# An expert-choice mixture on one core: gathered tokens and inner activations transposed in 32x32 blocks by VectorE, with two counters for the additions

**Profiler page.** How to read it: one execution, slowest core, us unless ns; L and a number is a source line. 1 busy time by engine, 2 the same in 40 slices (tenths; PEclk the granted TensorE clock), 3 DMA queues, 4 the chain that set the end, 5 groups by cost and what they waited for, 6 DMA issues and landing times.

```text
span 1487.5 us, 24381 instructions
## 1 busy us (share of the span) xinstructions
PE 1391.6 (94%) x10824; PEld 759.4 (51%) x10824; DVE 481.9 (32%) x1097; ACT 246.9 (17%) x479; POOL 71.3 (5%) x63
## 2 busy tenths in 40 slices
PE   6999999998999999999999984999999999999991
PEld 2455555657888875555555442444444444444440
DVE  6222137546666641103003674111111111111115
ACT  4311123233322332100000022000010000000100
POOL 0000000000000000000000001111111111111110
PEclk9999999999999999999999996999999999999995
DMA  9822221410000001332022046899999999999974
GB/s 383 350 98 113 81 89 57 170 57 16 2 2 2 2 16 42 128 120 120 23 88 77 40 176 266 314 395 387 398 400 400 401 396 399 399 399 396 400 283 152
DMA packets 32027, 298.92 MB, mean 201 GB/s; under 512 B 3435, under 2 KB 7659, under 8 KB 15580
## 3 DMA queue, kind: packets, MB, share of 16 engines
q1 hardware_dynamic: 20876, 270.93, 45.2%
q0 software_dynamic: 7680, 17.11, 4.5%
q10 hardware_dynamic: 3408, 9.96, 1.7%
HBM read 280.69 MB, written 17.30 MB: 200 GB/s over the span
## 4 chain that ended last, share of the span: by engine, by line
PE 65%; DVE 4%; DMA 1%; issue 1%; ACT 0%; POOL 0%; DVEq 0%; POOLq 0%
PE bank L530 63%; PE bank L895 1%; PE bank L930 1%; DVE hbuf L1732 1%; DVE front L1586 0%; DVE hbuf L1869 0%; DVE stats L1867 0%; DMA front<-u_dram,misc 0%; DVE misc L1783 0%; DMA y_dram<-front,misc 0%; DMA hbuf<-y_dram 0%; PE bank L935 0%; PE bank L471 0%; DVE misc L1781 0%; DVE front L1784 0%
## 5 line engine op out<-in xcount | busy, mean ns | idle before, releaser
L530 PE MATMUL bank<-front,ring 128*128 128x512 f32 (+1 forms) x1736 | 487.7, 441 | 1.8 <-DVE front L1296 0.9
L530 PE MATMUL bank<-ring,front 128*32 128x256 f32 (+3 forms) x3312 | 426.9, 458 | 2.2 <-DVE front L1843 2.2
L530 PEld LDWEIGHTS bank<-front,ring 128*128 128x128 f32 (+1 forms) x1736 | 264.8, 190 | 228.1 <-issue 222.3
L530 PEld LDWEIGHTS bank<-ring,front 128*32 128x32 f32 (+3 forms) x3312 | 178.8, 124 | 248.3 <-issue 208.2
L530 PE MATMUL bank<-front 128*32 128x256 f32 (+3 forms) x2976 | 275.6, 354 | 4.4 <-DVE front L1646 2.4
L530 PEld LDWEIGHTS bank<-front 128*32 128x32 f32 (+3 forms) x2976 | 166.9, 140 | 107.1 <-issue 81.7
L1849 DVE TENSOR_TENSOR front<-bank,front 128x512 f32<-128x512 f32 x16 | 11.1, 692 | 274.8 <-PE bank L530 274.8
L1375 DVE SCALAR_TENSOR_TENSOR front<-bank,pk,front 128x511 f32<-128x511 f32 x64 | 32.2, 546 | 99.4 <-ACT front L1014 98.8
L1586 DVE COPY_PREDICATED front<-ck,bank 128x256 f32<-128x256 uint32 (+1 forms) x120 | 52.8, 443 | 25.4 <-PE bank L530 23.0
L1206 ACT ACTIVATE front<-bank 128x512 f32<-128x512 f32 x16 | 9.6, 597 | 273.3 <-PE bank L530 273.3
L1698 DVE TENSOR_TENSOR front<-bank,front 128x512 f32<-128x512 f32 x8 | 5.5, 692 | 127.0 <-PE bank L530 127.0
(11 more groups left out here) (271 smaller groups left out, 899.1 us busy)
## 6 DMA issues: line engine op xcount, KB each, us to landing
ring<-w_e_gate_dram SPq DMA_DIRECT2D x32, 2048.0 KB, 13.8
ring<-w_e_up_dram SPq DMA_DIRECT2D x32, 2048.0 KB, 18.2
front<-w_e_down_dram SPq DMA_DIRECT2D x32, 2048.0 KB, 14.3
ring<-w_in_dram SPq DMA_DIRECT2D x11, 2048.0 KB, 8.0
ring<-w_mod_dram SPq DMA_DIRECT2D x10, 2048.0 KB, 13.3
front<-w_mod_dram SPq DMA_DIRECT2D x2, 2048.0 KB, 29.1
ring<-w_out_dram SPq DMA_DIRECT2D x2, 2048.0 KB, 7.6
h_spill<-hbuf ACTq DMA_DIRECT2D x1, 2560.0 KB, 16.4
```

The lines of the kernel that those rows point to most:

```text
L530: return pe.matmul(out, lhsT, rhs, start=(k == 0), stop=(k == n - 1))
```

**Old kernel.**

| | us |
|---|---|
| median of 3 runs | 1488.7 |
| the profiled execution's own time | 1489.27 |
| its span | 1487.5 |
| one expert, from one sample product silu * up on VectorE (1206.77) to the next (1240.01) | 33.24 |

**Computes.**

```python
def expert_choice_ffn(u, w_router, w_gate, w_up, w_down):   # 16 experts
    cap = EC_FACTOR * l // N_EXPERTS                        # 64 sample, 16 prompt tokens each
    probs = softmax(u @ w_router)
    aff, idx = lax.top_k(swapaxes(probs, 1, 2), cap)
    xs = u[bidx, idx]                                       # gathered tokens
    hid = silu(einsum('becd,edf->becf', xs, w_gate)) * einsum('becd,edf->becf', xs, w_up)
    ys = einsum('becf,efd->becd', hid, w_down) * aff[..., None]
    return zeros_like(u).at[bidx, idx].add(ys)
x = layer_norm(ALPHA * x + g2 * expert_choice_ffn(u, ...), ln2_g, ln2_b)
```

**Change tried.** The 8 transposes of gathered tokens by TensorE stay for the first expert alone. For the others, and for the inner activations, VectorE transposes 32x32 blocks from SBUF to SBUF: 12 instructions for the gathered tokens (each 32 partitions x 256 elements), 16 for the samples' product (32x128) and 16 for the prompt's (32x64). The modulation's multiply then works in SBUF. ScalarE's copy of the transposed samples goes. The additions of samples and prompt count on two semaphores; the four sample tiles are read back after the last sample addition, and the prompt tile after the last prompt addition. The unused rows 64 to 95 of `xg` are set to zero once, ahead of the first gather (the gather fills rows 0 to 79).

```diff
-            sp.wait_ge(sem("added"), 32 * E)
             for t in range(NT):
+                if t in (0, ST):
+                    sp.wait_ge(sem("added_s" if t < ST else "added_p"), 16 * E)
                 sp.dma_start(h[:, t, :], y_dram[P * t:P * t + P, :]).then_inc(sem(f"y_back{t}"), 16)
...
@@ TensorE, in the loop
-                pe.wait_ge(sem("xT"), e * 6 + 6)
+                pe.wait_ge(sem("xT"), e * 16 + 6)
...
-                pe.wait_ge(sem("hid_e"), e * 2 + 1)
-                for j in range(4):
-                    i = pe.transpose(bank[6][:, P * j:P * j + P], hd[:, P * j:P * j + P], ident)
-                i.then_inc(sem("hidT_mm"), 1)
-                gathered_transpose(e + 1)
-                pe.wait_ge(sem("hid_e"), e * 2 + 2)
-                for j in range(2):
-                    i = pe.transpose(bank[2][:, 256 + P * j:256 + P * j + P], hdc[:, P * j:P * j + P], ident)
-                i.then_inc(sem("hidT_mm"), 1)
-                pe.wait_ge(sem("hidT"), e + 1)
+                pe.wait_ge(sem("hidT"), e * 16 + 16)
                 pe.wait_ge(sem("ys"), e + 1)
                 sample(bank[7], hdT, 4).then_inc(sem("down_s_mm"), 1)
-                pe.wait_ge(sem("hidTc"), e + 1)
+                pe.wait_ge(sem("hidTc"), e * 16 + 16)
                 prompt(bank[5][:, 0:256], hdcT, 4).then_inc(sem("down_mm"), 1)
@@ ScalarE, in the loop
-                act.wait_ge(sem("hidT_mm"), e * 2 + 1)
-                A(hdT.rearrange("p (h j) s -> p h j s", h=2), by_block(6, 0, 64, 4), ACT.Copy).then_inc(sem("hidT"), 1)
@@ GpSimd, in the loop
-                pool.wait_ge(sem("xT_mm"), e + 1)
+                if e:
+                    pool.wait_ge(sem("xT"), 16 * e + 2)
+                else:
+                    pool.wait_ge(sem("xT_mm"), 1)
                 gather(min(e + 1, E - 1))
                 if e:
-                    pool.wait_ge(sem("added"), 32 * e)
+                    pool.wait_ge(sem("added_s"), 16 * e)
+                    pool.wait_ge(sem("added_p"), 16 * e)
@@ VectorE, ahead of the loop
             dve.wait_ge(sem("token_tr"), 1)
+            s.add(V.memset(xg[64:96, :], 0.0))
+            s.settle()
             V.tensor_copy(gather_row[0:CAP, :], bank[7][0:CAP, 0:E]).then_inc(sem("gather_row"), 1)
@@ VectorE: the modulated transpose of the next expert's tokens
+            def xT(e):
+
+                dve.wait_ge(sem("gathered"), 16 * e + 32)
+                for block in range(3):
+                    dst = xsT[:, :, 32 * block:32 * block + 32] if block < 2 else xcT
+                    src = xg[32 * block:32 * block + 32, :].rearrange("p (k q c) -> p k q c", k=KB, q=4)
+                    for q in range(4):
+                        V.transpose(dst[32 * q:32 * q + 32, :, :], src[:, :, q, :]).then_inc(sem("xT"), 1)
+                dve.wait_ge(sem("xT"), e * 16 + 18)
+                for c, (dst, width) in enumerate(((xsT, CAP_S), (xcT, CAP_C))):
+                    V.tensor_tensor(dst[:, :, 0:width], dst[:, :, 0:width], by_mod(c, 32, width), ALU.mult).then_inc(sem("xT"), 1)
+                shift(e * 16 + 20)
@@ VectorE, in the loop
                 V.tensor_tensor(hd, bank[1][:, :], sil, ALU.mult).then_inc(sem("hid_e"), 1)
+                dve.wait_ge(sem("hid_e"), e * 2 + 1)
+                for g in range(4):
+                    src = hd[32 * g:32 * g + 32, :].rearrange("p (k q c) -> p k q c", k=4, q=4)
+                    for q in range(4):
+                        V.transpose(hdT[32 * q:32 * q + 32, 4 * (g // 2):4 * (g // 2) + 4, 32 * (g % 2):32 * (g % 2) + 32], src[:, :, q, :]) \
+                            .then_inc(sem("hidT"), 1)
...
                 V.tensor_tensor(hdc, bank[5][:, 256:512], silc, ALU.mult).then_inc(sem("hid_e"), 1)
-                dve.wait_ge(sem("hidT_mm"), e * 2 + 2)
-                V.tensor_copy(hdcT.rearrange("p (h j) s -> p h j s", h=4), by_block(2, 256, 32, 2)).then_inc(sem("hidTc"), 1)
-                xT(e + 1)
+                dve.wait_ge(sem("hid_e"), e * 2 + 2)
+                for g in range(4):
+                    src = hdc[32 * g:32 * g + 32, :].rearrange("p (k q c) -> p k q c", k=2, q=4)
+                    for q in range(4):
+                        V.transpose(hdcT[32 * q:32 * q + 32, 2 * g:2 * g + 2, :], src[:, :, q, :]).then_inc(sem("hidTc"), 1)
+                xT(e)
```

More of the change, by code:

```diff
@@ L888, in _ @@
             i.then_inc(sem("lane_tr"), 1)
[L891 to L896, removed]
             pe.wait_ge(sem("g2row"), 6)
-            gathered_transpose(0)
+            pe.wait_ge(sem("gathered"), 16)
+            for k in range(KB):
+                i = pe.transpose(bank[3 + k // 4][:, CAP * (k % 4):CAP * (k % 4) + CAP], xg[0:CAP, P * k:P * k + P], ident[0:CAP, 0:CAP])
+            i.then_inc(sem("xT_mm"), 1)
             pe.wait_ge(sem("lane_rows"), 2)
@@ L1247, in _ @@
                 pool.indirect_dma_start(y_halves, bass.IndirectOffsetOnAxis(ap=add_row[:, 0, e:e + 1], axis=0), ys, None,
-                                        compute_op=ALU.add).then_inc(sem("added"), 16)
+                                        compute_op=ALU.add).then_inc(sem("added_s"), 16)
                 pool.wait_ge(sem("ysc"), e + 2)
                 pool.indirect_dma_start(y_quarters, bass.IndirectOffsetOnAxis(ap=add_row[:, 1, e:e + 1], axis=0), ysc, None,
-                                        compute_op=ALU.add).then_inc(sem("added"), 16)
+                                        compute_op=ALU.add).then_inc(sem("added_p"), 16)
         @block.vector
@@ L1828, in _, with by_mod @@
             dve.wait_ge(sem("g2row"), 6)
[L1830 to L1841, removed]
+            def by_mod(c, block, width, k0=0, nk=KB):
+                return modT[:, 48 * c + block + k0:48 * c + block + k0 + nk].unsqueeze(2).to_broadcast([P, nk, width])
@@ L1842, in xT, with shift @@
+            def shift(done):
+                dve.wait_ge(sem("xT"), done)
                 for c, (dst, width) in enumerate(((xsT, CAP_S), (xcT, CAP_C))):
                     V.tensor_tensor(dst[:, :, 0:width], dst[:, :, 0:width], by_mod(c, 24, width), ALU.add).then_inc(sem("xT"), 1)
-            xT(0)
+            def xT(e):
[9 more added lines that the diff above has]
+                shift(e * 16 + 20)
@@ L1846, in _ @@
+            dve.wait_ge(sem("xT_mm"), 1)
+            for c, (dst, a, width) in enumerate(((xsT, 0, CAP_S), (xcT, CAP_S, CAP_C))):
+                for j in range(2):
+                    src = bank[3 + j][:, 0:4 * CAP].rearrange("p (k s) -> p k s", k=4)[:, :, a:a + width]
+                    V.tensor_tensor(dst[:, 4 * j:4 * j + 4, 0:width], src, by_mod(c, 32, width, 4 * j, 4), ALU.mult).then_inc(sem("xT"), 1)
+            shift(4)
             with dve.Fori(0, E) as e:
```

**After the run.** The edit cost 3.4% of the run time.

The changed kernel takes 1539.35 us (median of 4 runs, 1537.57 to 1539.85) against 1488.2 us: a ratio of 1.0343, 95% interval 1.033 to 1.0355. It is 51 us slower, far above the range given. Its profiled execution has a span of 1538.0 us, 50.5 us more than before.

The account below looks back on a forecast made before the run. The prediction took TensorE, never idle in the expert stage, as the bound, with weight loads nearly as tight. Gains of 4.5 (stage) + 2.8 (end) - 1.0 (fill) = 6.3 us gave 1482.4 us, range 1474 to 1491.

Parts of the forecast that it names:

- TensorE never idles in the expert stage and its 14 transposes (1.42 us) can be traded for VectorE work: Expert stage, between last up and first down product: removing TensorE's transposes returns about 0.5 of 1.42 us per expert.
- a transpose of 32x128 takes 0.22 us, 0.09 us of it fixed, and 16 take 3.5 us: VectorE after the sample product: price estimated from four multiplies, about 1.04 us per 1000 elements plus 0.09 us each.
- VectorE's queue of about 13 us ends in time for the next expert: VectorE after the sample product: its total, about 13 us, ends ahead of the next expert's start, 15.5 us after it.
- The other side: Transposes near 0.35 us: down product 1.1 us later, next expert delayed some 4 us, about 1550 us; chance of slower 0.16.
- the loads allow only 3 to 5 us: Weight loads in the expert stage: some 3 to 5 us can be gained before TensorE waits for weights; 4.5 us taken.
- the separate counters bring 2.8 us at the end: Kernel end: read-back waits for the sample addition, about 3.3 us before the prompt one; VectorE's queue returns 0.5 us.
- the fill costs about 1 us: Before the first gather: filling xg, 1024 elements, loses about 1 us.

**Why the prediction was wrong.**

The main cause: 44 short VectorE transposes per expert work on 32 partitions each, and almost every one writes another group of 32 than the one before. Such an instruction does not overlap with its predecessor (0.303 us long, they start 0.332 us apart) and costs 0.20 us plus 1.03 us per 1000 elements per partition; where the group stays, the fixed part is 0.06 us. With the 32 inner transposes of an expert reordered so that four in a row read and write the same group (misplacing the values), the kernel took 1484.4 us; with the group changing each time it took 1536.2 us, and as written 1539.35 us, against 1488.2 us before. By a rule of the Trainium skill, VectorE: DVE Perf Modes, section "Two Vector instructions with no wait between them", a Vector instruction is held until all earlier ones have finished when an input or its output starts in another quadrant (32 partitions) than the last one read or written in the same memory. The traces agree for a change of the output's group alone and of both groups together, at 0.14 us an instruction (0.33 against 0.19 us for 32x128). No run here changes the input's group alone.

Step by step:

- *That TensorE never idles in the expert stage and its 14 transposes (1.42 us) can be traded for VectorE work.* The place was right, the 1.42 us was misread. It is the chain from TensorE's four sample transposes to ScalarE's copy, not TensorE's work: with the gathered tokens' 8 transposes alone moved to VectorE the interval was 1.41 us and the kernel 1487.3 us, no faster than before. Moving those could gain nothing.
- *That a transpose of 32x128 takes 0.22 us, 0.09 us of it fixed, and 16 take 3.5 us.* This is the step that failed. The rate was right (1.03 against 1.04 us per 1000 elements); the fixed part was taken from four multiplies that keep all 128 partitions and overlap. It measured 0.20 us, a transpose 0.332 us, and the 16 took 5.32 us. The down product started 6.17 us after silu * up instead of 4.9 us before: 1.28 us lost per expert where 0.5 us was to be won. Where the reordered transposes brought the 16 down to 3.63 us, near the 3.5 us of the prediction, the kernel took 1484.4 us, near the 1482.4 us of the prediction.
- *That VectorE's queue of about 13 us ends in time for the next expert.* The same term, 44 times over: 18.2 us. With the later down product TensorE could have started 16.8 us after silu * up, and waited about 1.6 us for the tokens. The two waits make 2.9 us an expert, 43.7 us over the 15 intervals; where the clock fell, the longer down product took the place of the second wait. Putting the token transposes back on TensorE removed the second wait: 1513.8 us.
- *The other side: a transpose near 0.35 us, down product 1.1 us later, next expert delayed by some 4 us, 1550 us.* It described what happened, for another reason (twice the time per element), with 0.332 us per transpose measured. By its own 0.35 us the 16 take 5.6 us and the down product comes some 1.5 us later, not 1.1; measured were 1.28 us, and with the second wait 2.9 us an expert. It was given too small a chance: with 16 of them in a gap of 4.1 us, 0.04 us more on each was enough to turn the gain into a loss.
- *That the loads allow only 3 to 5 us.* In the changed kernel they never mattered: in two windows of the stage a load took at most 14.6 us from issue to landing, against 18.3 and 19.5 us before. With the reordered transposes, at 32.84 us per expert, this rose from 16.6 us at most to 22.6 us late in the stage, so the queue did fall behind as argued. But TensorE was not seen to wait for weights, though the 15 intervals were 6.0 us shorter than before: the cap of 3 to 5 us was set too low.
- *That the separate counters bring 2.8 us at the end.* Mostly not. VectorE's queue delayed the last scaled sample result: it came 18.2 us after the last silu * up, instead of 12.1 us. From that result to the first tile's statistics it then took 9.2 us instead of 11.7 us. With the inner transposes put back on TensorE the read-back went out 2.1 us earlier after silu * up than before, but its first tile took 5.0 us to arrive instead of 3.6 us, and 0.7 us was left.
- *That the fill costs about 1 us.* It takes 0.91 us, and the first expert's gate product starts 0.9 us later beyond the lag that was there before the changed part. Behind it stands 1.2 us that was not foreseen: the first expert's gate and up products for the samples took 24.23 us instead of 23.05, with a granted clock of 0.81 from 927.8 to 933.0 us where it was 1.00 from 925.0 to 930.0 before. In all seven kernels with the fill they took 23.56 to 24.24 us; what the fill has to do with it was not separated.
- *Not foreseen: the clock.* In 10 of the 16 experts the granted clock fell to 1.2 GHz after TensorE's idle of 2.63 us, and the down product took 12.3 us instead of 10.68 us. In the changed kernel VectorE's queue hides this: with TensorE kept busy in the wait the kernel still took 1535.4 us and 36.11 us an expert. With the gathered tokens back on TensorE nothing hid it, and in 3 experts it cost 5.1 us of the 25 us by which that kernel is slower than before.

**What to carry to other kernels.**

Price a string of short VectorE instructions by whether each starts on the same group of 32 partitions, in and out, as the one before it: here 0.06 us fixed if it does and 0.20 us if not. A full transpose by 32x32 blocks needs every pairing of an input group with an output group, so from one block to the next at least one of the two changes. In the order used here the output changed each time, and sixteen times 0.33 us for 32x128 is 5.3 us against 1.4 us for TensorE's transposes and the copy; an order that keeps the output's group and changes only the input's was not run. And before work is taken off the busiest engine, see whether it ran under a wait that will stay: eight of these fourteen transposes did.

**What the runs showed of the hardware.**

- Over groups that change, fp32 VectorE transposes took, from start to start, 0.266, 0.332 and 0.464 us for 32 x 64, 128 and 256, and copies of the same shapes 0.214, 0.248 and 0.313 us. With four in a row on one group, the 16 transposes of 32x128 took 3.63 us instead of 5.32 us and the 16 of 32x64 took 2.56 us instead of 4.25 us, with a signal on each in both.
- A TensorE idle of 2.63 us was followed by the 1.2 GHz level in some experts and not in others; with an idle of 1.92 us it came in 3 of the 15 intervals, and with 1.27, 0.94 and 0.73 us in none.
